# Second block reordered on TensorE, and two more places for the first expert's weights

## What was changed

Four things change. The first pair of convolution projections is computed for the first three tiles of tokens before the last tile is turned, and for the last tile afterwards. The scores of the first two attention steps are issued ahead of the last tile of v, and the copy of that tile follows the first softmax. Six of the eight matmuls of the first output projection are issued within the last two attention steps, in another PSUM bank, and no output projection waits for all four tiles of attention, only for its own. The places for weights grow by two for the first expert alone (loads 7 and 13 go there); the arena grows by what a smaller scratch for dynamic DMA frees, and the later loads shift by two places in the ring.

```diff
-TOTAL = 53200
+SCRATCH = 2048
+TOTAL = 53200 + (16384 - SCRATCH) // 4
 SLOTS = 12
+PRE = [KD - 1, SLOTS + 1]
-W2_AT = 4 * FF
+W2_AT = (4 - len(PRE)) * FF
+PRE_AT = XOFF + NT * D
+SMALL = PRE_AT + FF
...
-        SM = [UT2.rearrange("p k c -> p (k c)")[:, 512 * i:512 * (i + 1)] for i in range(6)]
+        SM = [A[:, 512 * i:512 * (i + 1)] for i in range(6)]
...
+        PRE_IN = [A[:, WS:WS + FF], A[:, PRE_AT:PRE_AT + FF]]
+        def place(n, first):
+            return n - sum(n > m for m in PRE) if first else n - len(PRE)
...
             def expert_loads(e, first):
                 for n in range(CHUNKS):
-                    if first and n == SLOTS - 2:
+                    i = place(n, first)
+                    if first and n == PRE[0]:
+                        continue
+                    if first and i == SLOTS - 2:
                         sp.wait_ge(s["op2_psum"], 8)
-                    if not first or n >= SLOTS:
+                        sp.dma_start(PRE_IN[0], chunk(0, PRE[0])).then_inc(pre_in[0], 16)
+                    if first and n == PRE[1]:
+                        sp.dma_start(PRE_IN[1], chunk(0, n)).then_inc(pre_in[1], 16)
+                        continue
+                    if first and i >= SLOTS:
+                        sp.wait_ge(s["ring_used"], n - SLOTS - (1 if n - SLOTS - len(PRE) < PRE[0] else 0))
+                    if not first:
                         sp.wait_ge(s["ring_used"], e * CHUNKS + n - SLOTS + 1)
-                    sp.dma_start(RING[n % SLOTS], chunk(e, n)).then_inc(ring_in[n % SLOTS], 16)
+                    sp.dma_start(RING[i % SLOTS], chunk(e, n)).then_inc(ring_in[i % SLOTS], 16)
...
@@ ScalarE
-            for t in range(1, NT):
+            for t in range(1, NT - 1):
                 v_out(t)
...
                 probs2(2 * n), probs2(2 * n + 1)
+                if n == 0:
+                    v_out(NT - 1)
...
@@ TensorE
             turn_row(NT - 1)
-
+            conv_in2(0, 1, 0, S - P)
             pe.wait_ge(s["ut_ready"], 5 + NT)
+            conv_in2(0, 0, S - P, S), conv_in2(0, 1, S - P, S)
             pe.wait_ge(s["xo_done"], 2 * NT)
-            for j in range(4):
+            for j in range(1, 4):
...
+                if i == 3 * NT - 1:
+                    pe.wait_ge(s["zT_evac"], 2 * NT)
+                    pe.wait_ge(s["lv_ready"], 1)
+                    scores2(0), scores2(1)
                 wg = group(g)
                 project(PS[:, 4 + i % 4, :], lambda k: UT2[:, k, t * P:(t + 1) * P], lambda k: wg[:, k, :], "z_psum")
...
             for n in range(NT * 4):
                 if n + 2 < NT * 4:
                     scores2(n + 2)
+                if n == 1:
+                    pe.wait_ge(s["v_evac"], NT)
                 if n >= 1:
                     values2(n - 1)
                 turn_p2(n)
+                if n == NT * 4 - 2:
+                    pe.wait_ge(s["y2_done"], 4)
+                    out_project2(0, 0, 3)
+                if n == NT * 4 - 1:
+                    out_project2(0, 3, 6)
             values2(NT * 4 - 1)
-            pe.wait_ge(s["yt2_evac"], NT)
-            pe.wait_ge(s["y2_done"], 4)
             pe.wait_ge(s["tab_in"], 112)
...
-    nc = bacc.Bacc("TRN2", target_bir_lowering=False, num_devices=1)
+    nc = bacc.Bacc("TRN2", target_bir_lowering=False, num_devices=1, dynamic_dma_scratch_size=SCRATCH)
```

More of the change, by code:

```diff
@@ L70 @@
 XOFF = WS + 2 * WSLOT
-SMALL = XOFF + NT * D
+PRE_AT = XOFF + NT * D
+SMALL = PRE_AT + FF
 PRM = {}
@@ L299, in build @@
         ring_in = [sem(f"ring_in{i}") for i in range(SLOTS)]
+        pre_in = [sem(f"pre_in{i}") for i in range(len(PRE))]
+        def place(n, first):
+            return n - sum(n > m for m in PRE) if first else n - len(PRE)
         ws_level, level = [], [0, 0]
@@ L1164, in residual2 @@
                 xs = X[:, t, n * 512:(n + 1) * 512]
-                dve.tensor_tensor(xs, xs, PS[:, i % 4, :], ALU.add).then_inc(s["xo2_done"], 1)
+                dve.tensor_tensor(xs, xs, PS[:, (i - 1) % 4 if i else 7, :], ALU.add).then_inc(s["xo2_done"], 1)
             def rowT_out2(t, f):
@@ L1559, in _, with conv_in2 @@
                 out_project(2 * t + 1)
+            def conv_in2(j, f, c0, c1):
+                g, blk = 8 + j // 2, f * 256 + (j % 2) * P
+                if f == 0 and j % 2 == 0 and c0 == 0:
+                    pe.wait_ge(ws_in[g % 2], ws_level[g])
+                wg = group(g)
+                i = project(PS[:, (2 * j + f) % 4, c0:c1], lambda k: wg[:, k, blk:blk + P], lambda k: UT2[:, k, c0:c1])
+                if c1 == S:
+                    i.then_inc(s["f2_psum"], 1)
+            pe.wait_ge(s["ut_ready"], 5 + NT - 1)
+            pe.wait_ge(s["xo_done"], 2 * NT - 2)
+            conv_in2(0, 0, 0, S - P)
             turn_row(NT - 1)
+            conv_in2(0, 1, 0, S - P)
             pe.wait_ge(s["ut_ready"], 5 + NT)
+            conv_in2(0, 0, S - P, S), conv_in2(0, 1, S - P, S)
             pe.wait_ge(s["xo_done"], 2 * NT)
-            for j in range(4):
-                g = 8 + j // 2
-                if j % 2 == 0:
-                    pe.wait_ge(ws_in[g % 2], ws_level[g])
+            for j in range(1, 4):
                 if j >= 2:
                     pe.wait_ge(s["cu_done"], j - 1)
[L1570 to L1573, removed]
+                conv_in2(j, 0, 0, S), conv_in2(j, 1, 0, S)
             def turn_z(i):
@@ L1599, in conv, with scores2 @@
                 ins.then_inc(s["conv_psum"], 1)
+            def scores2(n):
+                t, j = n // 4, n % 4
+                if n >= 2:
+                    pe.wait_ge(s["nm2_ready"], 2 * n - 2)
+                for f in range(2):
+                    pe.matmul(PS[:, 2 * (n % 2) + f, :], QT2[64 * f:64 * f + 64, j, t * P:(t + 1) * P], KT2[64 * f:64 * f + 64, j, :],
+                              start=True, stop=True).then_inc(s["s2_psum"], 1)
             for i in range(3 * NT):
@@ L1623, in _ @@
                     ins.then_inc(s["var_psum"], 1)
[L1626 to L1633, removed]
             def turn_p2(n):
@@ L1655, in values2, with out_project2 @@
                 ins.then_inc(s["pv2_psum"], 1)
[L1657 to L1660, removed]
+            pe.wait_ge(s["v_evac"], NT - 1)
+            def out_project2(i, k0, k1):
+                t, n = i // 2, i % 2
+                if t == 0 and k0 == 0:
+                    pe.wait_ge(ws_in[(13 + n) % 2], ws_level[13 + n])
+                if k0 == 0:
+                    pe.wait_ge(s["yt2_evac"], t + 1)
+                if i >= 5 and k0 == 0:
+                    pe.wait_ge(s["xo2_done"], i - 3)
+                wg = group(13 + n)
+                for k in range(k0, k1):
+                    ins = pe.matmul(PS[:, (i - 1) % 4 if i else 7, :], YT2[:, k, t * P:(t + 1) * P], wg[:, k, :], start=k == 0, stop=k == KD - 1)
+                if k1 == KD:
+                    ins.then_inc(s["op2_psum"], 1)
             for n in range(NT * 4):
@@ L1666, in _ @@
                 turn_p2(n)
+                if n == NT * 4 - 2:
[3 more added lines that the diff above has]
+                    out_project2(0, 3, 6)
             values2(NT * 4 - 1)
-            pe.wait_ge(s["yt2_evac"], NT)
-            pe.wait_ge(s["y2_done"], 4)
             pe.wait_ge(s["tab_in"], 112)
[L1672 to L1682, removed]
+            pe.wait_ge(s["nm2_ready"], 2 * 4 * NT)
             def router_turn(t, f):
@@ L1704, in _ @@
             for t in range(NT):
-                out_project2(2 * t, 0)
                 if t >= 1:
+                    out_project2(2 * t, 0, 4)
                     router_turn(t - 1, 1)
-                out_project2(2 * t, 1)
+                    out_project2(2 * t, 4, KD)
+                else:
+                    out_project2(0, 6, KD)
                 if t >= 1:
@@ L1711, in _ @@
                     logits(t - 1, 1)
-                out_project2(2 * t + 1, 0)
+                out_project2(2 * t + 1, 0, 4)
                 router_turn(t, 0)
-                out_project2(2 * t + 1, 1)
+                out_project2(2 * t + 1, 4, KD)
                 if t >= 1:
@@ L1755, in gather_turn, with up13 @@
                 i.then_inc(s["xT_psum"], 1)
-            def up13(e, third):
+            def up13(e, third, first):
                 bank = 3 if third else 0
@@ L1761, in up13 @@
                     n = k + (KD if third else 0)
-                    slot = RING[n % SLOTS]
-                    pe.wait_ge(ring_in[n % SLOTS], (2 * e + 1 + n // SLOTS) * 16)
+                    i = place(n, first)
+                    slot, filled, v = RING[i % SLOTS], ring_in[i % SLOTS], 2 * e + i // SLOTS + 1
+                    if first and n in PRE:
+                        slot, filled, v = PRE_IN[PRE.index(n)], pre_in[PRE.index(n)], 1
+                    pe.wait_ge(filled, v * 16)
                     for c, w in FCH:
@@ L1775, in expert @@
                     pe.wait_ge(s["ht_evA"], e)
-                up13(e, False)
+                up13(e, False, first)
```

(4 more changed lines are left out.)

## What the kernel has to compute

```python
def second_block(x, ...):
    h = rms_norm_2(x, norm1_g)
    z = h @ w_in                                  # q | k | v | conv a | conv b, 512 columns each
    q, k = rope(rms_norm_2(heads(q))), rope(rms_norm_2(heads(k)))   # 8 heads of 64
    attn = three dilated windowed attentions, mixed by their log-sum-exp
    conv = silu(layer_norm(depthwise_conv(a * sigmoid(b), 31 taps)))
    x = x + concat([attn, conv]) @ w_out          # (512, 1024) @ (1024, 1024)
    return x + expert_choice_moe(rms_norm_2(x, norm2_g), w_router, w1, w3, w2)

def expert_choice_moe(h, w_router, w1, w3, w2):   # 16 experts, 64 tokens each
    aff = softmax(h @ w_router)
    gate, idx = top_k(aff.T, 64)
    for e in range(16):                           # w1, w3: (1024, 2816), w2: (2816, 1024)
        ye = (silu(h[idx[e]] @ w1[e]) * (h[idx[e]] @ w3[e])) @ w2[e]
        out[idx[e]] += gate[e] * ye
```

## Where the time went without the edit

| | |
|---|---|
| median of 3 runs | 2019.83 us (2016.29 to 2021.52) |
| profiled execution, its own time | 2020.46 us |
| its span | 2018.7 us |
| busy: TensorE, VectorE, ScalarE | 1805.0, 450.4, 217.9 us |
| moved by DMA | 598.53 MB, mean 296 GB/s |
| the experts' weights | 384 loads, 1408.0 KB each |
| chain that ended last, by engine | DMA 49%, PE 39%, the queue that issues loads 6%, DVE 3%, ACT 2% |

### One profiled run, no edit

The page is one execution under the profiler, slowest core; times in us unless marked ns, Lnnn a source line. Parts: engine busy times, 40 slices in busy tenths (PEclk is TensorE's granted clock), DMA queues, the critical chain, the costliest instruction groups (busy, mean ns, idle before and its releaser), DMA issues.

```text
span 2018.7 us, 20339 instructions
## 1 busy us (share of the span) xinstructions
PE 1805.0 (89%) x8256; PEld 762.7 (38%) x8256; DVE 450.4 (22%) x955; ACT 217.9 (11%) x427; POOL 15.1 (1%) x30
## 2 busy tenths in 40 slices
PE   7999999999998969998898898888988989889887
PEld 4545465443445524333233232332332323323322
DVE  2452254223454231112010120110101201012011
ACT  2131033101245110000000000000000000000000
POOL 0000001000000000000000000000000000000000
PEclk9899999999999979999999999999999999999999
DMA  6102110223122449999999999999999999999998
GB/s 238 53 0 65 61 42 1 77 85 93 42 84 83 204 178 425 424 425 426 426 425 425 425 425 425 426 426 425 425 425 425 426 426 426 425 425 425 426 425 343
DMA packets 82035, 598.53 MB, mean 296 GB/s; under 512 B 8824, under 2 KB 18168, under 8 KB 32712
## 3 DMA queue, kind: packets, MB, share of 16 engines
q1 hardware_dynamic: 81992, 597.93, 71.8%
HBM read 591.38 MB, written 2.10 MB: 294 GB/s over the span
## 4 chain that ended last, share of the span: by engine, by line
DMA 49%; PE 39%; SPq 6%; DVE 3%; ACT 2%; issue 1%; DVEq 0%; ACTq 0%
DMA arena<-in_w 49%; PE PS L1281 15%; PE PS L1766 6%; SPq L399 5%; PE PS L1680 3%; PE PS L1799 2%; PE PS L1448 2%; PE PS L1445 1%; PE PS L1597 1%; PE PS L1434 1%; PE PS L1403 1%; PE PS L1653 1%; PE PS L1334 1%; ACT arena L686 1%; PE PS L1736 1%
## 5 line engine op out<-in xcount | busy, mean ns | idle before, releaser
L1766 PE MATMUL PS<-arena 128*64 128x512 f32 (+1 forms) x3072 | 639.7, 562 | 112.6 <-DMA arena<-in_w 111.7
L1766 PEld LDWEIGHTS PS<-arena 128*64 128x64 f32 x3072 | 207.7, 136 | 545.0 <-issue 354.6
L1799 PE MATMUL PS<-arena 128*64 128x512 f32 x1408 | 323.7, 596 | 25.0 <-ACT arena L730 13.1
L1281 PE MATMUL PS<-arena 128*128 128x512 f32 (+5 forms) x848 | 328.7, 548 | 3.2 <-DVE arena L1055 1.4
L1281 PEld LDWEIGHTS PS<-arena 128*128 128x128 f32 (+1 forms) x848 | 154.4, 195 | 166.9 <-issue 158.0
L1799 PEld LDWEIGHTS PS<-arena 128*64 128x64 f32 x1408 | 114.1, 137 | 224.4 <-issue 166.4
L1246 DVE TENSOR_TENSOR arena<-arena,PS 128x1408 f32<-128x1408 f32 x16 | 25.9, 1621 | 699.2 <-PE PS L1766 699.2
L726 ACT ACTIVATE arena<-PS 128x1408 f32<-128x1408 f32 x16 | 21.5, 1344 | 742.6 <-PE PS L1766 742.6
L1813 PE MATMUL PS<-arena 64*128 64x512 f32 x256 | 76.7, 626 | 8.9 <-DVE arena L1240 8.1
L1255 DVE COPY arena<-PS 128x512 f32<-128x512 f32 x16 | 11.1, 691 | 329.0 <-PE PS L1799 329.0
L1263 DVE TENSOR_TENSOR arena<-arena,PS 128x512 f32<-128x512 f32 x128 | 77.9, 681 | 20.4 <-PE PS L1813 20.4
(11 more groups left out here) (251 smaller groups left out, 1024.5 us busy)
## 6 DMA issues: line engine op xcount, KB each, us to landing
arena<-in_w SPq DMA_DIRECT2D x384, 1408.0 KB, 34.6
arena<-in_w_in SPq DMA_DIRECT2D x5, 2048.0 KB, 7.9
arena<-in_w_in SPq DMA_DIRECT2D x8, 1024.0 KB, 6.5
arena<-in_w_out SPq DMA_DIRECT2D x4, 2048.0 KB, 7.8
arena<-arena SPq DMA_DIRECT2D x64, 67.5 KB, 2.2
arena<-in_tab SPq DMA_DIRECT2D x1, 2304.0 KB
arena<-in_w_in SPq DMA_DIRECT2D x1, 2176.0 KB, 18.8
arena<-in_x SPq DMA_DIRECT2D x4, 512.0 KB, 6.3
```

What stands on the lines that cost most here:

```text
L1281: i = pe.matmul(dst, lhs(k), rhs(k), start=k == 0, stop=k == KD - 1)
L1766: i = pe.matmul(PS[64 * f:64 * f + 64, bank + c // 512, 0:w], XE[:, k, :], slot[:, f * FH + c:f * FH + c + w], start=k == 0, stop=k == KD ...
L1799: ins = pe.matmul(PS[64 * d:64 * d + 64, 6, :], HT[:, j, 64 * f:64 * f + 64], W2R[:, f, j, d * 512:(d + 1) * 512], start=f == 0 and j == 0 ...
```

## On the chip

The edit saved 1.1% of the run time.

The kernel after takes 1996.99 us (median; 1996.49 to 1998.50) against 2019.93 us before (2016.29 to 2021.52). The ratio is 0.9888, 95% interval 0.9875 to 0.9901, which is 22.6 us, 20.0 to 25.2. It is faster by 1.1%, and the interval does not reach 1. The profiled execution took 1996.74 us, its span is 1995.0 us.

A forecast was written before the change was run, and what follows sets the result against it. TensorE was taken as bound first by short waits between stages, then from about 742 us by the expert weight stream, which sets the end. Terms of 7.5, 3, 3.5 and 6.8 sum to 20.8: 2019.8 - 20.8 = 1999.0 us, range 1995 to 2007.

The forecast's parts named there:

- four terms: Tile split 7.5 us, first scores about 3, output projection passes 3.5, two more loads 6.8; sum 20.8 us.
- The end follows the start of the first expert, one to one: At the expert weight stream: an earlier first expert start, and every load already placed by then, comes off the end.
- Two more loads in place: In the load queue, idle for 18 us: two more loads of 3.39 us each are placed, saving 6.8 us.
- a slower stream by the smaller scratch for dynamic DMA: Expert weight stream: scratch cut to an eighth; 2% of 1261 us costs 25 us, about 2024 us; slower overall 0.04.
- The split of the first pair of projections: Conv projections around the last turn of rows: running from 397.2 us, the split was taken to save 7.5 us.
- The count by passes: First pair of conv projections: ends at 412.8 us when split, instead of 421.2, with passes of 0.43 at full clock.
- a microsecond was taken off for weight loads: In the two 128-column parts, near 2.1 us each: weight loads may cost a microsecond, so 7.5 us was taken.
- The first scores ahead of the last v: Attention start: scores pass a 6.9 us chain; ScalarE's copy of that v between two softmaxes leaves only about 3 us.
- The first output projection within the attention: Attention's end: 12 passes, 5.2 us, enter two 1.1 us gaps, hiding 2.2; a 0.70 us wait goes; 3.5 us taken.
- partly gone: First 24 output projection passes: the clock loss, 12.26 us against 10.3, may partly go, within the 3.5 us term.

## Looking back

### Why the prediction was right

The forecast was 1999 us, between 1995 and 2007, from four terms that sum to 20.8 us; measured were 1996.99 us and 22.6 us less by the ratio. The main cause is that the stream of expert weights, which sets the end, restarts earlier and with two loads more in place: the first expert starts 17.2 us earlier (721.35 instead of 738.52), since TensorE waits less and loses less to its clock ahead of it, and the two loads take another 6.5 us off. All four terms lie in the intervals of their experiments; the size of one was right for a reason that does not hold. These are the milestones of the traces, in us from the start of the span:

| kernel | last chain of the first block | first matmul of the first expert | end of the span | from that matmul to the end |
|---|---|---|---|---|
| before | 390.16 | 738.52 | 2018.7 | 1280.2 |
| after | 388.67 | 721.35 | 1995.0 | 1273.6 |
| the two places alone | 388.38 | 737.45 | 2011.0 | 1273.6 |
| the projections split, alone | 388.92 | 728.00 | 2008.3 | 1280.3 |
| extra matmuls in the two waits | 389.04 | 732.36 | 2011.9 | 1279.5 |
| the first scores ahead of the last v, alone | 390.35 | 737.15 | 2017.1 | 1280.0 |
| the output projection in the attention, alone | 390.55 | 734.78 | 2015.0 | 1280.2 |

**The end follows the start of the first expert, one to one.** This was the base of the sum, and it held. Behind the first expert's first matmul there are 1279.5 to 1280.3 us in every kernel with 12 places and 1273.6 in both with 14, wherever the start lies. The stream ran at 425 to 426 GB/s in all seven. Of the 23.7 us between the two profiled spans, 17.2 are the earlier start and 6.5 the two loads; but 1.5 of the 17.2 lie ahead of the changed code, in a clock that fell in one trace and not in the other (0.84 from 340 to 345 us before, 1.00 after), so that the change itself made some 22.2.

**Two more loads in place: forecast 6.8 us, measured 6.7 alone (4.4 to 8.7).** The queue stood idle for 18 us ahead of the first expert, and two loads of 3.39 us fit into that. The restart of the stream waits for the first place to come free, which is not later than before. The way in which the forecast could have failed, a slower stream by the smaller scratch for dynamic DMA, did not come: with the two places alone it ran at 425 GB/s.

**The split of the first pair of projections: forecast 7.5 us, measured 8.9 alone (5.5 to 12.1) and 8.5 in the trace.** The count by passes gave 8.4, and a microsecond was taken off for weight loads in the narrow, 128-column parts. That was the mis-sized part: the two narrow parts took 3.7 us where 4.2 were counted, so that nothing of the microsecond was needed. The waits of 3.95 and 1.38 us give some 5 us; 0.43 us were left, for the next weights, which the count did not have. The other 3.5 are the clock, which the count had in it as passes at their full pace: with five extra matmuls, which do nothing for the kernel, in the same two waits, the kernel became 3.4 us faster (1.0 to 5.7), because the granted clock stayed at 1.00 where it had been 0.50, the lower of TensorE's two levels (1.2 of 2.4 GHz), after 3.95 us without a matmul. The Trainium skill (TensorE: Matmul & The Clock Gate, What's actually happening) says that "the default state is throttled, and activity releases the throttle"; the trace agrees, with 0.50 after the wait and 1.00 when it was filled.

**The first scores ahead of the last v: forecast 3, measured 3.0 alone (1.0 to 5.0) and 3.2 in the trace, but not for the reason given.** The prediction held that of the 6.9 us of the chain that they pass only about 3 are saved, because ScalarE's copy of the last v now stands between the first two softmaxes; it had no sum for the 3. ScalarE does stand 5.68 us for that v in the kernel after, and the chain that ended last runs through its copy at 576.46 us. But what could be won was TensorE's idle time. From the start of the last three tiles of v to the first product with v that waits for ScalarE's copy of a finished tile it was 42.82 us before, and 39.69 with this change alone, with TensorE busy 38.81 and 38.74 us. So 4.0 us of idle time became 0.95, and an earlier copy could have won at most those 0.95 in this stretch. That the number came out was luck.

**The first output projection within the attention: forecast 3.5 us, measured 5.1 alone (3.2 to 7.1) and 4.8 in the trace.** The interval holds the forecast, but by the trace this term was sized too small. Twelve passes of 0.43 us moved, the two steps grew by 2.8 us, and a wait of 0.70 us went, together 3.1 us where the sum had 2.9. The clock loss in the passes behind the attention was put at "partly gone", 0.6 us, and 1.7 went: the 24 passes took 12.26 us before, the 12 that stand there now take 5.25, at full clock. That loss was not in every execution: with the old order of these passes, two traces of five took 10.57 us for the 24, without the loss.

**What else differs between the two traces.** The gather ahead of the first expert, behind 12.5 us of waiting for the choice of tokens, takes 5.77 us after and 5.01 before, with a mean granted clock of 0.63 and 0.73. The sum did not have these 0.8 us. They are not shown to come from the change: in the five kernels with a single edit, none of which touches the gather, it took 5.2 to 6.4 us.

### What to carry to other kernels

Where a stream of weights sets the end, look for its restart: here every microsecond by which the first user started earlier, and both loads that fitted into the idle time ahead of it, came off the end, and a short wait 1600 us ahead of the end was worth its full length. A wait on TensorE costs more than its length if the clock falls in it (here 8.5 us for 5), so independent matmuls there, even pieces of a later chain, can be worth more than the idle time that they fill. When work is moved ahead on an engine, count that engine's idle time in the stretch, not the length of the work that is passed: here the 4.0 us that TensorE stood idle, and not the 6.9 us of the chain, bounded the gain.

### What the runs showed of the hardware that was not expected

The clock can fall, or not, with the same instructions. The first 48 passes of the first block's output projection, which no edit touches, took 22.56 us before, with the scores ahead and with the projection in the attention, and 20.87 us in the other four traces. So two traces can differ by 1.7 us at a place that is the same in both, and a local gain has to be read between two milestones that enclose the edit. Even then some doubt stays: the stage from there to the output projection of the second block took 254.7 and 253.8 us in two traces with the same code in it.

Matmuls that do nothing can make a kernel faster: five of them, 4.3 us of work at 0.43 us a pass, in two waits gained 3.4 us (1.0 to 5.7).
